# The last RMS norm of a fused two-model kernel, computed per token after the transposition instead of before it

**Trace summary.** How to read it: one execution, slowest core, us unless ns; L and a number is a source line. 1 busy time by engine, 2 the same in 40 slices (tenths; PEclk the granted TensorE clock), 3 DMA queues, 4 the chain that set the end, 5 groups by cost and what they waited for, 6 DMA issues and landing times.

```text
span 2184.4 us, 34499 instructions
## 1 busy us (share of the span) xinstructions
PE 2075.1 (95%) x13292; PEld 1837.5 (84%) x13292; DVE 1513.3 (69%) x2312; ACT 1024.3 (47%) x1702; POOL 9.2 (0%) x33
## 2 busy tenths in 40 slices
PE   6999999998999999999987889998999998999997
PEld 4698888887877888888866689998999997899996
DVE  3678668587667586857777778887866774555554
ACT  4362323336666562332346765555644654344444
POOL 0000000000000000000000000000000000000000
PEclk9999999999999999999998999999999997899998
DMA  8847445441112345657541127773555541355551
GB/s 312 302 169 232 139 154 176 141 131 59 59 59 78 116 143 166 198 175 263 202 126 59 34 91 278 240 241 105 178 189 173 156 154 46 110 174 178 182 184 52
DMA packets 253716, 339.86 MB, mean 156 GB/s; under 512 B 23847, under 2 KB 232578, under 8 KB 250514
## 3 DMA queue, kind: packets, MB, share of 16 engines
q1 hardware_dynamic: 253586, 338.07, 46.7%
HBM read 337.00 MB, written 1.05 MB: 155 GB/s over the span
## 4 chain that ended last, share of the span: by engine, by line
PE 79%; DVE 10%; ACT 7%; issue 4%; DMA 0%; SPq 0%; DVEq 0%; POOL 0%; ACTq 0%
PE bank L1617 24%; PE bank L1619 23%; PE bank L1618 23%; PE bank L2392 4%; DVE w_lo L2454 1%; ACT p_raw L1249 1%; DVE norm L2481 1%; PE bank L1669 1%; ACT w_hi L910 1%; ACT p_raw L1237 1%; DVE p_all L2938 1%; PE bank L1688 1%; ACT norm L1003 1%; DVE norm L2487 1%; DVE neg_max L2947 0%
## 5 line engine op out<-in xcount | busy, mean ns | idle before, releaser
L910 ACT ACTIVATE w_hi<-w_raw 128x1024 fp32r<-128x1024 f32 x443 | 462.8, 1052 | 460.4 <-PE bank L1619 460.0
L2454 DVE TENSOR_TENSOR w_lo<-w_raw,w_hi 128x1024 fp32r<-128x1024 f32 x443 | 536.7, 1219 | 42.7 <-ACT w_hi L910 39.6
L1617 PE MATMUL bank<-g_hi,w_hi 128*128 128x256 f32 (+1 forms) x1728 | 549.9, 318 | 7.5 <-DVE g_lo L2992 3.5
L1618 PE MATMUL bank<-g_lo,w_hi 128*128 128x256 f32 (+1 forms) x1728 | 545.5, 316 | 0.0
L1619 PE MATMUL bank<-g_hi,w_lo 128*128 128x256 f32 (+1 forms) x1728 | 545.4, 316 | 0.0
L1617 PE MATMUL bank<-h_hi,w_hi 128*128 128x512 f32 (+3 forms) x1360 | 465.3, 342 | 13.7 <-DVE h_lo L2491 9.9
L1618 PE MATMUL bank<-h_lo,w_hi 128*128 128x512 f32 (+3 forms) x1360 | 458.4, 337 | 0.0
L1619 PE MATMUL bank<-h_hi,w_lo 128*128 128x512 f32 (+3 forms) x1360 | 458.3, 337 | 0.0
L1617 PEld LDWEIGHTS bank<-g_hi,w_hi 128*128 128x128 f32 x1728 | 331.2, 192 | 37.4 <-issue 6.0
L1619 PEld LDWEIGHTS bank<-g_hi,w_lo 128*128 128x128 f32 x1728 | 331.1, 192 | 20.5
L1618 PEld LDWEIGHTS bank<-g_lo,w_hi 128*128 128x128 f32 x1728 | 331.3, 192 | 19.5
(11 more groups left out here) (451 smaller groups left out, 2775.7 us busy)
## 6 DMA issues: line engine op xcount, KB each, us to landing
w_raw<-in_mlp_w SPq DMA_DIRECT2D x128, 1024.0 KB, 5.6
mod_raw<-in_mod_w SPq DMA_DIRECT2D x96, 768.0 KB, 4.6
first_raw<-in_mod_w SPq DMA_DIRECT2D x24, 1024.0 KB, 5.8
w_raw<-in_w_expert_gate SPq DMA_DIRECT2D x16, 1024.0 KB, 5.6
w_raw<-in_w_expert_up SPq DMA_DIRECT2D x16, 1024.0 KB, 5.6
w_raw<-in_w_expert_down SPq DMA_DIRECT2D x16, 1024.0 KB, 5.4
w_raw<-in_diff_w_qkv SPq DMA_DIRECT2D x12, 1024.0 KB, 5.1
w_raw<-in_fourier_w SPq DMA_DIRECT2D x8, 1024.0 KB, 5.6
```

Of the source, the lines that this page charges most:

```text
L910: act.activation(W_hi[n % RING][:, :].rearrange("p (k c) -> p k c", c=P), w_raw[slot][:, :, place, :], ACT.Copy).then_inc(s("w_hi"), 1)
L1617: pe.matmul(dst, w_hi, r_hi, start=start, stop=False)
L1618: pe.matmul(dst, w_hi, r_lo, start=False, stop=False)
L2454: dve.tensor_tensor(W_lo[n % RING][:, :].rearrange("p (k c) -> p k c", c=P), w_raw[slot][:, :, place, :], W_hi[n % RING][:, :].bitcast(F32 ...
```

**Timings so far.**

| | before |
|---|---|
| time, median of 3 launches | 2183.66 us (2182.51 to 2184.19) |
| time of the profiled launch | 2186.1 us |
| its span | 2184.4 us |
| busy: PE, DVE, ACT | 2075.1, 1513.3, 1024.3 us |
| last product of the last expert (L2392) begins | 2164.16 us |
| first addition onto `X` (L3448) begins | 2164.47 us |
| product with ones (L1701) begins | 2170.53 us |
| reciprocal (L2481) begins, lasts | 2172.30 us, 1.75 us |
| first transposition (L2444) begins | 2175.11 us |
| last copy (L1609) begins, lasts | 2180.73 us, 0.60 us |
| stores of 512 KB (L845) | 2, 2.6 us from issue to landing |

**Computes.**

```python
def rmsnorm(x, w):
    xf = x.astype(jnp.float32)
    y = xf * lax.rsqrt(jnp.mean(xf * xf, axis=-1, keepdims=True) + EPS)
    return (y * w.astype(jnp.float32)).astype(x.dtype)
...
    h = h + hier_moe(rmsnorm(h, norm_ffn_w[l]), ...)
    return rmsnorm(h, final_norm_w)[:, N_META:]
```

**Change tried.** The root, the scaling and the squares move behind the transpositions. TensorE turns each pair of channel tiles of `X` as soon as the pair has the expert outputs, for both token tiles of a half before the next half. ScalarE squares each turned bank (128 tokens x 512 channels) with `accum_out`, which leaves the sum of the squares of each token in one column of `row_sums`. VectorE adds the two halves of the channels, ScalarE takes the root of 128x2 values, VectorE their reciprocal, and one `scalar_tensor_tensor` for each bank multiplies it by the factor of its token and by the weight row. The weight row is loaded by a DMA that broadcasts it to all 128 partitions, into the place of `h_lo`. A small root on ScalarE ahead of the squares has no use for its result. The output is stored in four DMAs of 256 KB in place of two of 512 KB. The product with ones and the copies are gone.

```diff
--- before.py
+++ after.py
@@ -296,7 +296,7 @@
 
 NORMS = [("mlp0", True, TOK), ("mix1", True, TOK), ("mlp1", True, TOK),
          ("mix2", True, TOK), ("mlp2", True, LAT), ("mix3", True, LAT), ("mlp3", True, LAT),
-         ("win", True, TOK2), ("ffn_2", True, LAT), ("final_2", False, LAT)]
+         ("win", True, TOK2), ("ffn_2", True, LAT)]
 LATE = ("mlp2", "mlp3", "win", "ffn_2")
 SPLIT_NORMS = {name for name, split, _ in NORMS if split}
 SKEW = ("mlp0", "mix1", "mlp1")
@@ -324,6 +324,7 @@
 
 
 SUM_AFTER = 3
+ROW_NORMS = 6
 LAG = 2
 MOD_RING = 4
 MOD_COLS = 6 * D // BLOCKS
@@ -579,6 +580,9 @@
         E_hi = [sb(f"E_hi{j}", [P, 2, LAT], F32R) for j in range(2)]
         E_lo = [sb(f"E_lo{j}", [P, 2, LAT], F32R) for j in range(2)]
         zero_row = sb("zero_row", [1, TOK])
+        row_sums = sb("row_sums", [P, 2, 2])
+        row_scale = sb("row_scale", [P, 2])
+        final_rows = sb("final_rows", [P, D], over=at["h_lo"])
         out_rows = sb("out_rows", [P, 2, D])
         assert base <= 229344, base
 
@@ -839,11 +843,14 @@
             for x in range(1 + 3 * EXPERT_TURNS, EXPERTS):
                 load_experts(x, x)
             load_unit(u + 3 * EXPERTS - 1, [(down_rows, w_down[EXPERTS - 1])])
+            sp.wait_ge(s("x_done"), X_AT["moe"])
+            sp.dma_start(final_rows[:, :], a["final_norm_w_2"].rearrange("(o c) -> o c", o=1).to_broadcast([P, D])).then_inc(s("small_in"), 16)
             out_v = out[0].rearrange("(t p) d -> p t d", p=P)
-            for tt in range(2):
-                sp.wait_ge(s("out_rows"), 2 * tt + 2)
-                sp.dma_start(out_v[:, tt, :], out_rows[:, tt, :]).then_inc(s("out"), 16)
-            sp.wait_ge(s("out"), 32)
+            for n in range(4):
+                c = slice(512 * (n % 2), 512 * (n % 2 + 1))
+                sp.wait_ge(s("out_rows"), n + 1)
+                sp.dma_start(out_v[:, n // 2, c], out_rows[:, n // 2, c]).then_inc(s("out"), 16)
+            sp.wait_ge(s("out"), 64)
 
 
         @block.gpsimd
@@ -1598,15 +1605,15 @@
                     expert_turn(1 + j, i)
             for x in range(1 + 3 * EXPERT_TURNS, EXPERTS):
                 expert_turn(x)
-            for k in range(KT):
-                if k % 2 == 0:
-                    act.wait_ge(s("y_added"), k // 2 + 1)
-                square("final_2", LAT, k)
-            root("final_2", LAT)
-            apply("final_2", LAT, [(0, LAT, lambda k: vcol("final_norm_w_2", k), None)], None)
-            for n in range(4):
-                act.wait_ge(s("out_turned"), n + 1)
-                act.activation(out_rows[:, n // 2, 512 * (n % 2):512 * (n % 2 + 1)], psum[n][:, :], ACT.Copy).then_inc(s("out_rows"), 1)
+            act.activation(row_scale[:, :], eps[:, :], ACT.Sqrt).then_inc(s("row_norm"), 1)
+            for half in range(2):
+                for tt in range(2):
+                    act.wait_ge(s("out_turned"), 2 * half + tt + 1)
+                    act.activation(out_rows[:, tt, 512 * half:512 * (half + 1)], psum[2 * tt + half][:, :], ACT.Square,
+                                   accum_out=row_sums[:, half, tt:tt + 1]).then_inc(s("row_norm"), 1)
+            act.wait_ge(s("row_norm"), ROW_NORMS + 6)
+            act.activation(row_scale[:, :], row_sums[:, 0, :], ACT.Sqrt, bias=eps[:, 0:1],
+                           scale=1.0 / D).then_inc(s("row_norm"), 1)
 
 
         @block.tensor
@@ -2435,13 +2442,13 @@
             for x in range(1 + 3 * EXPERT_TURNS, EXPERTS):
                 expert_turn(x)
             expert_out(EXPERTS - 1, 6 * EXPERTS - 2)
-            norm_sum("final_2", LAT)
-            for tt in range(2):
-                for half in range(2):
-                    n = 2 * tt + half
+            for half in range(2):
+                for tt in range(2):
                     for k in range(4):
-                        pe.wait_ge(s("h"), H_AT["final_2"] + 4 * half + k + 1)
-                        ins = pe.transpose(psum[n][:, k * P:(k + 1) * P], X[:, 4 * half + k, tt * P:(tt + 1) * P], ident[:, :])
+                        if tt == 0 and k % 2 == 0:
+                            pe.wait_ge(s("y_added"), 2 * half + k // 2 + 1)
+                        ins = pe.transpose(psum[2 * tt + half][:, k * P:(k + 1) * P],
+                                           X[:, 4 * half + k, tt * P:(tt + 1) * P], ident[:, :])
                     ins.then_inc(s("out_turned"), 1)
 
 
@@ -3447,12 +3454,16 @@
             for b in range(4):
                 dve.tensor_tensor(X[:, 2 * b:2 * b + 2, 0:LAT], X[:, 2 * b:2 * b + 2, 0:LAT],
                                   psum[4 + b][:, :].rearrange("p (m c) -> p m c", m=2), ALU.add).then_inc(s("y_added"), 1)
-                if b:
-                    for k in range(2 * b - 2, 2 * b):
-                        add_square("final_2", LAT, k)
-            for k in range(KT - 2, KT):
-                add_square("final_2", LAT, k)
-            norm_rest("final_2", LAT)
+            dve.wait_ge(s("row_norm"), ROW_NORMS + 5)
+            dve.tensor_tensor(row_sums[:, 0, :], row_sums[:, 0, :], row_sums[:, 1, :], ALU.add).then_inc(s("row_norm"), 1)
+            dve.wait_ge(s("row_norm"), ROW_NORMS + 7)
+            dve.reciprocal(row_scale[:, :], row_scale[:, :]).then_inc(s("row_norm"), 1)
+            dve.wait_ge(s("row_norm"), ROW_NORMS + 8)
+            dve.wait_ge(s("small_in"), 16 * 8)
+            for n in range(4):
+                tt, c = n // 2, slice(512 * (n % 2), 512 * (n % 2 + 1))
+                dve.scalar_tensor_tensor(out_rows[:, tt, c], psum[n][:, :], row_scale[:, tt:tt + 1], final_rows[:, c],
+                                         ALU.mult, ALU.mult).then_inc(s("out_rows"), 1)
 
 
 DFT_N = 256
```

**Estimate beforehand.** The chain after the last expert product was taken as the bound: squares done at 2169.2 us, reciprocal 2170.0, evacuations 2172.9, about 3 us of store, span near 2175.9, 8.5 us less. Predicted 2175.3 us, 8 in 10 between 2173.3 and 2177.8.

**Effect.** About level: a run takes 0.48% less time than it did.

| | before | after |
|---|---|---|
| median | 2183.12 us (5 launches, 2182.36 to 2184.19) | 2173.03 us (5 launches, 2170.78 to 2175.08) |
| profiled launch: time, span | 2186.1, 2184.4 us | 2173.29, 2171.4 us |
| first addition onto `X` begins | 2164.47 us | 2161.08 us |
| tail: from there to the end of the span | 19.9 us | 10.3 us |

The ratio is 0.9952, with a 95% interval of 0.9942 to 0.9963: the kernel is 10.1 us faster by the medians. The profiles split this in two. The tail, the only part where the change alters the order of the work, is 9.6 us shorter.

The account below looks back on a forecast made before the run.

Parts of the forecast that it names:

- The bound: After the last expert product, nothing is left to hide work behind: 20 us of one chain, predicted 8.5 us less.
- The full clock for the transpositions: Transpositions starting 1 us after the products should still find clock 1.00, taking half of the old 0.26 us each.
- The first turned bank: In the tail, the first group of transpositions is out at about 2166.2 us, the last at 2167.9 us.
- The squares: ScalarE's four squares bound the stage after the transpositions, 0.73 us each with the read of the sums, until 2169.2 us.
- The factor and the evacuations: After the squares: addition 0.2, root 0.3, reciprocal 0.2, with handovers 2170.0 us; four evacuations at 0.69 to 0.75 us, 2172.9 us.
- The store: After the last evacuation, about 3 us of store; quarters starting early may take off a few tenths.
- The weight row: Broadcast to 128 partitions before the evacuations; it has some 25 us to arrive.
- The strongest way to a slower end: Broadcast of one 4 KB row needs about 40 us, evacuations start at about 2179 us, kernel takes 2189 us or more.
- the start of the squares: ScalarE's squares in the tail follow the first transposed group, out at about 2166.2 us.
- the range: Kernel time 8 in 10 between 2173.3 and 2177.8 us, around a prediction of 2175.3 us.
- the forecast's own sum: The span ends near 2175.9 us instead of 2184.4 us, 8.5 us less; kernel time predicted at 2175.3 us.

**Why the prediction was right in its direction and wrong in its size.**

**Main cause.** The kernel became faster because the chain behind the last expert product shrank from 19.9 to 10.3 us, and most of that is the turned layout behind the sum. The tail is what lies between the start of the first addition of the expert outputs and the end of the span. With the tokens on the partitions the root and the reciprocal are over two columns (0.17 us in place of 1.75 us for the reciprocal), and one operation per bank scales, weights and evacuates (2.73 us in all). Before, scaling, transpositions and copies took 7.3 us from the end of the reciprocal, and these rows of the kernel before stood on the chain:

```profile
2170.53 1.22 PE L1701 MATMUL bank<-norm,ones 128*128 128x256 f32 x2 [6.09 <-DVE norm L2475]
2172.30 1.75 DVE L2481 RECIPROCAL norm<-norm 128x256 f32<-128x256 f32 x1 [1.82 <-ACT norm L958]
2174.54 3.91 ACT L972 ACTIVATE x<-norm,vec 128x256 f32<-128x256 f32 x8 [2.28 <-DVE norm L2487]
2175.11 5.59 PE L2444 MATMUL bank<-ident,x 128*128 128x128 f32 x16 [3.35 <-ACT x L972]
```

By steps, the sums of squares give 2.8 of the 9.6 us, the root 0.2, the reciprocal 1.6, all that follows up to the last output value 4.5, and the store 0.5. With only the old sums of squares put back, the tail was 12.9 us: 7.0 of the 9.6 us come from other parts of the change, and the sums give 2.6 us.

**What it is not.** Fusing the two factors alone, in the old layout, shortened the tail only to 18.8 us. Taking the fused evacuation apart in the new layout left it at 13.1 us. Smaller parts, each undone alone, cost 1.45 us (transpositions no longer beside the additions), 1.07 us (no table load ahead of time) and 0.5 us (two stores in place of four). These amounts overlap with the steps above and are not to be added.

**What was not tested alone: the clock.** The product with ones (1.22 us) and the last ten transpositions (2.60 us) stood on the old chain with a granted clock of 0.50 (1.2 GHz); the changed kernel has no such product, and its transpositions had 1.00 (2.4 GHz). By halving these two durations, up to about 1.9 of the 9.6 us could come from the clock with the old order of work left as it was. This is an estimate.

**The bound: right.** The forecast said that nothing else runs in this stretch, so that every step of the chain counts in full. The tail lost 9.6 us and the median 10.1 us.

**The full clock for the transpositions: right.** They were expected to find the clock of the products. They had 1.00 (2.4 GHz) and started 0.11 us apart in unbroken rows, the old ones at 0.50 (1.2 GHz) 0.21 us apart; the 0.26 us that the forecast halved held waits too. The first turned bank was out 1.8 us into the tail, as forecast. It does not hold for every later start: held back until after all additions, the transpositions lost the full clock 3.9 us into the tail, and the last of the sixteen started 0.21 us apart.

**The squares: too dear, the largest error of a single step.** The forecast took 0.73 us for each, 3.0 us for the four, by the 1.18 us between two starts of squares over 1,024 columns of 1.06 us each. They came every 0.60 us, took 2.47 us with the last read, and ended 4.3 us into the tail instead of 4.7 us. The distance of 1.18 us holds a wait that the changed kernel does not have: at the start of the kernel each square waits by a semaphore for the one before (`act.wait_ge(s("row_norm"), tt)`), and starts 0.02 us after the read of its sum has ended (10.43 + 0.19 against 10.64 us). The read in question, from the kernel before:

```profile
10.43 0.19 ACT L1211 ACTIVATION_READ_ACCUMULATOR row_squares<-x_rows 128x1 f32 x1
```

The changed squares wait for their bank alone, and the next one starts 0.09 us before the read ends (2163.49 against 2163.39 + 0.19 us). This is read from the code and the traces; no run put the wait into the changed kernel. The read also runs beside the end of its own square, with 0.11 us between its start and the end of the square. The Trainium skill, "ScalarE: Activation LUTs", section "What ACT_TABLE_LOAD costs", has back-to-back ACTIVATEs overlap by about 93 ns; here it is a square and a read that overlap, by about as much.

**The factor and the evacuations: slightly too dear.** From the last read of a sum to the first evacuation the forecast allowed 0.8 us, and 0.75 us were measured. The evacuations were taken at 2.9 us and took 2.73 us.

**The store: too dear by almost as much.** About 3 us were carried over from the 512 KB stores. With 256 KB in the last one the span ended 2.54 us after the last evacuation, and with 512 KB stores put back it was 3.06 us. The forecast named this as a few tenths and did not put it into the sum.

**The weight row: in time, as forecast.** The strongest way to a slower end was a broadcast of the weight row that takes 40 us and holds up the evacuations. The row was issued at 2133.7 us, 32 us before the first evacuation, and the DMA engines, which moved 262 GB/s from 2134 to 2140 us, moved 3 GB/s up to 2145 us and nothing up to 2150 us. So it was there some 20 us before it was needed. That way was also overpriced in its own terms: evacuations from 2179 us end the span near 2185 us, and not at 2189 us.

Together these make the tail 10.3 us where the forecast had 11.4 us, so 9.6 us were gained and not 8.5 us. Of the 1.1 us between, 0.5 us are the squares, 0.5 us the store, 0.2 us the evacuations; the start of the squares came 0.1 us later than forecast.

**The rest of the time: the trunk, and the range.** The forecast was 2175.3 us, with 2173.3 us as its lower end, and 2173.03 us were measured. Of the 2.3 us between, 1.1 us is the tail. Another 0.5 us is the kernel before itself, whose median was 2183.66 us of three launches and 2183.12 us of five. About 0.5 us of the faster median is left for the trunk, the work ahead of the tail, which the forecast took as unchanged. The last 0.1 us is in the forecast's own sum: 2183.66 less 8.5 us is 2175.2 us. The range held 2.0 us below the forecast and 2.5 us above it, while one and the same kernel moves by more than that: 13 launches of the kernel before ran from 2178.76 to 2186.67 us, and seven of them on one chip from 2180.05 to 2186.67 us. So what failed are two terms of the sum, the four squares (3.0 us, measured 2.47 us) and the store (3.0 us, measured 2.54 us), together with a range that put the movement of the trunk at nothing. The mechanism held.

The profiles show where the trunk moves. First and last of the 32 exponentials of the third mixer (durations, then first and last start), and the row of one stretch with the granted clock as third number from the end. First the kernel before:

```profile
L1415 ACT ACTIVATE mp_raw<-bank,m_max x32: 677/687/691, 1170.5 to 1275.7; 128x512 f32<-128x512 f32 x32
...
```

```profile
1230.00:1290.00 60.00, 50.09 (x316) 44.40 (x315) 40.85 (x78) 36.76 (x79) 0.00 (x0) 0.88 0.06 18
```

The changed kernel:

```profile
L1422 ACT ACTIVATE mp_raw<-bank,m_max x32: 677/687/691, 1171.2 to 1272.9; 128x512 f32<-128x512 f32 x32
...
```

```profile
1230.00:1290.00 60.00, 49.59 (x341) 44.04 (x339) 41.31 (x81) 37.28 (x83) 0.00 (x0) 0.97 0.06 18
```

The changed kernel with the evacuation in two steps, whose code is that of the changed kernel up to the last four operations on VectorE:

```profile
L1422 ACT ACTIVATE mp_raw<-bank,m_max x32: 677/687/693, 1171.4 to 1276.5; 128x512 f32<-128x512 f32 x32
...
```

```profile
1230.00:1290.00 60.00, 50.15 (x310) 44.24 (x310) 40.82 (x79) 37.23 (x81) 0.00 (x0) 0.88 0.06 18
```

The stretch between first and last takes 105.2, 101.7 and 105.1 us. That is 3.5 us less after the change, the whole of the 3.4 us by which the trunks of the two profiles differ, and it comes back in a kernel that has the change. The granted clock is 0.88, 0.97 and 0.88. The first addition of the tail starts at 2164.5, 2161.1 and 2165.7 us. So the change does not take these 3.4 us away in every launch. Whether it makes the short form more frequent stays open: of six profiles of kernels with the turned tail five have the stretch at 101.4 to 101.7 us and one at 105.1 us, and the two with the old tail have it at 105.2 and 104.2 us. What makes the clock fall more often in one launch than in another was not tested either.

**What to carry to other kernels.**

In a tail where one chain sets the end, count what each step costs in its layout. If a reduction gives one value for each output row, turn the data first, so that root and reciprocal shrink to a few columns and scale, weight and evacuation become one pass; then store the last computed piece on its own. Before a distance between two starts is carried over from another place of the kernel, look in the code for what the second one waits for there. When a change of under half a per cent is forecast, take the spread of several launches into the range before the precision of the sum.

**What the runs showed of the hardware.**

- A read of the accumulated sum costs ScalarE almost nothing between squares of 128x512 that do not wait for one another: they start every 0.60 us with the read, and a copy of that size takes 0.60 us. Where each square of 128x1024 waits for the one before, the starts are 1.18 us apart for 1.06 us of work.
- Transpositions of 128x128 fp32 in an unbroken row start 0.11 us apart at a granted clock of 1.00 and 0.21 us apart at 0.50. When TensorE stood idle for 2.57 us behind the products and then turned sixteen tiles, the clock fell to 0.50 in the midst of them, 3.9 us into the tail; with the first tiles turned 0.78 us behind the products it was 1.00 until 7.2 us into the tail.
- A table load of 1.28 us had the root start 0.01 us behind it. The Trainium skill, "ScalarE: Activation LUTs", section "What ACT_TABLE_LOAD costs", has the same 1283 ns for the load, and the trace agrees; the 1.38 us of draining that it adds are not seen, so the measurement decides.
- Two products with a single moving column, fp32, take 1.02 us, hardly less than the 1.22 us of the one with 256 columns before the change; the granted clock was 0.50 in both. The two need four weight loads of 0.93 us together, the one needs two of 0.50 us together.
- What follows the last value of the output took 2.53 to 2.55 us with stores of 256 KB and 3.05 to 3.06 us with stores of 512 KB.
- The 13 launches of the kernel before spread over 8 us (0.36%), and two profiles of the same code differ by 3.4 us within 105 us, with the granted clock at 0.88 and at 0.97 in 60 us of it.
